# Front of a hybrid decoder layer: convolution tails copied by ScalarE, memory keys among the first pass' blocks, gates, decays and masks at other slots

### What is the reference?

```python
z = rmsnorm(x, g_mix) @ w_in            # blocks: x, gelu gate, u, v, o, and 8 gate columns
xc, tail = causal_conv(xr, conv_state, w, b)     # width 4; tail = last 3 inputs, an output
r, i = sigmoid(xc @ w_a + b_a), sigmoid(xc @ w_x + b_x)
a = exp(-8 * r * softplus(-lam))
h_t = a * h_{t-1} + sqrt(1 - a*a) * (i * xc)              # RG-LRU
uc = silu(causal_conv(u, ...)); q, k = uc @ w_q, uc @ w_k # mLSTM, chunks of 128
# per chunk: scores * exp(dmat - m_t), inter-chunk weight exp(inter - m_t), C and n carried on
mk, mv = rmsnorm(mem) @ w_mk, rmsnorm(mem) @ w_mv         # memory keys and values, outputs
```

### What was edited?

- The first x block's loads: the first weight block waits for the fifth piece of x, the second for the eighth (before: none and the fourth).
- The first block's products take both halves of x (six banks) and two of three gate banks (banks 6 and 7); the third gate bank follows.
- The last 3 columns are copied from PSUM by ScalarE into `xt0`/`ut0` and `xt1`/`ut1`, where VectorE copied them (`tail_x`, `tail_u`); the convolution's heads are copied or zeroed by VectorE in `conv` and `diagonals`.
- Memory keys go after slots 5, 11 and 15 of rounds 1 to 3; the staging of mem, x and normed x at other slots; memory sums, second norm sum and the second pass' gate products and rows too.
- LRU gates one or two slots later, with their exponentials and root in functions of their own; the decays one chunk a slot at slots 18 to 21 (before all at 27), keys at 20 (26), masks at 23 of the round before (0 of the next), the products of the sample tokens copied by ScalarE (VectorE).
- Some stores of sample states are later in the sync engine's list.

```diff
 for _k in range(4):
-    STAGE_AT[(0, 11 + _k)] = [_k]
+    STAGE_AT[(1, _k)] = [_k]
+for _k, _s in enumerate((5, 7, 8, 10, 12, 14)):
+    STAGE_AT[(1, _s)] = [4 + _k]
...
 for _k in range(10):
-    STAGE_AT[(3, _k)] = [26 + _k]
+    STAGE_AT[(2, _k)] = [10 + _k]
+for _k in range(4):
+    STAGE_AT[(2, 12 + _k)] = [20 + _k]
+for _k in range(12):
+    STAGE_AT[(3, _k)] = [24 + _k]
+MK_AT = {(1, 5): 0, (1, 11): 1, (1, 15): 2, (2, 5): 3, (2, 11): 4, (2, 15): 5, (3, 5): 6, (3, 11): 7}
...
+        g0 = Ring([6, 7], TK)
...
             def pass0_slot(u, s):
-                if s == 5:
+                if s == 6:
                     lru_gates(acc0, 0, 2 * u)
-                if s == 13:
+                if s == 15:
                     lru_gates(acc0, 0, 2 * u + 1)
...
-                if (u, s) == (0, 15):
+                if (u, s) == (1, 4):
                     mem_sums(acc0)
-                if (u, s) == (2, 0):
+                if (u, s) == (2, 11):
                     norm_sum(1)
+                if (u, s) == (3, 13):
+                    e.wait_ge(DVE.sem, DVE.at("xn", 1, 15))
+                    for ti in range(3):
+                        gate_products(acc0, 1, ti, xn1)
+                if (u, s) in MK_AT:
+                    mem_keys(acc0, MK_AT[(u, s)])
...
-                    columns(acc0, "u", (0, u, j, ti), slot, xn0, j, ti, *((ACT, "u", 0, u, j, ti) if ti < 2 else (DVE, "mtail", 0, u, j)))
+                    columns(acc0, "u", (0, u, j, ti), slot, xn0, j, ti, ACT, "u", 0, u, j, ti)
...
                 t = e.activation(xrb[:, j, 4 + t0:4 + t0 + n], PS[:, b, 0:n], AF.Copy)
-                if q == 0 and ti == 2:
-                    t = e.activation(xrS[:, 2 * u + j, :], PS[:, b, n:n + NS], AF.Copy)
+                if ti == 2:
+                    dst, m = ((xt0, n + NS), (xt1, n))[q]
+                    t = e.activation(dst[:, 2 * u + j, :], PS[:, b, n - 3:m], AF.Copy)
...
-            e.wait_ge(PE.sem, PE.at("mk", 7))
-            e.wait_ge(DVE.sem, DVE.at("mk", 7))
-            for t in out_mem:
-                e.wait_ge(t.sem, t.at("mk"))
-            gate_rows(acc, 1)
...
             def conv(ring, q, u, j):
                 cg = 2 * u + j
-                if j == 0:
-                    e.wait_ge(ACT.sem, ACT.at("x", q, u, j, 2))
+                e.wait_ge(ACT.sem, ACT.at("x", q, u, j, 2))
                 step()
+                if q == 1:
+                    e.tensor_copy(xrb[:, j, 1:4], xt0[:, cg, 0:3]).then_inc(DVE.sem, DVE.up())
...
-            def tail_u(ring, q, u, j):
-                e.wait_ge(ACT.sem, ACT.at("u", q, u, j, 2))
-                step()
-                e.tensor_copy(ub[:, j, 1:4], mtail[:, 2 * u + j, :]).then_inc(DVE.sem, DVE.up())
-                step()
-                e.tensor_copy(mtail[:, 2 * u + j, :], PS[:, ring.bank(("u", q, u, j, 2)), 327:330]).then_inc(DVE.sem, DVE.up("mtail", q, u, j))
...
             def pass0_slot(u, s):
+                if s == 1 and u > 0:
+                    lru_state(0, 2 * u - 1)
                 if s == 2:
-                    tail_x(acc0, 0, u, 0)
                     conv(acc0, 0, u, 0)
-                if s == 5:
-                    tail_x(acc0, 0, u, 1)
-                if s == 7:
+                if s == 8:
+                    diagonals(0, u, 0)
+                if s == 9:
                     lru_state(0, 2 * u)
+                    diagonals(0, u, 1)
                     conv(acc0, 0, u, 1)
...
             def mixer_slot(u, s):
                 if u > 0:
-                    if s == 0:
-                        masked(h)
...
+                    if s == 17:
+                        values_g(u, 0)
...
-                    if s == 27:
-                        values_g(u, 0)
+                    if s == 23:
                         keys_w(u, 0)
+                        masked(u)
...
             e.dma_start(out=wgb[:, :, :], in_=w_g_d).then_inc(in_g.sem, in_g.up(by=16))
+            e.wait_ge(in_x0[4].sem, in_x0[4].at())
             load_h(0)
-            e.wait_ge(in_x0[3].sem, in_x0[3].at())
+            e.wait_ge(in_x0[7].sem, in_x0[7].at())
             load_h(1)
```

More of the change, by code:

```diff
@@ L382, in build_program @@
         for u in range(4):
[L383 to L387, removed]
+            for s, nm, b in ((5, "x", u), (11, "u", 8 + u), (15, "v", 12 + u)):
+                plan_h((nm, 0, u), w_in_d[b])
+                if (u, s) in MK_AT:
+                    plan_h(("mk", MK_AT[(u, s)]), w_mk_d[MK_AT[(u, s)]])
         plan_h(("ge", 0), w_in_d[4])
@@ L457, in norm_sum, with gate_products @@
                     e.matmul(PS[:, b, 0:n], onesf[:, :], src[:, t0:t0 + n], start=True, stop=True).then_inc(PE.sem, PE.up("xr", q, ti))
+            def gate_products(ring, q, ti, xn_):
+                t0, n = TM[ti]
+                b = take_in(ring, ("g", q, ti), ACT, "g", q, ti)
+                for c in range(16):
+                    t = e.matmul(PS[0:36, b, 0:n], wgb[:, c, :], xn_[:, c, t0:t0 + n], start=c == 0, stop=c == 15)
+                t.then_inc(PE.sem, PE.up("g", q, ti))
             def columns(ring, name, key, slot, xn_, j, ti, of, *mark):
@@ L573, in tensor_program @@
             slot, hi = h_in(("x", 0, 0))
-            gb = [take_in(acc0, ("g", 0, ti), ACT, "g", 0, ti) for ti in range(3)]
-            xb = [take_in(acc0, ("x", 0, 0, 0, ti), *((ACT, "x", 0, 0, 0, ti) if ti < 2 else (DVE, "rtail", 0, 0, 0))) for ti in range(3)]
+            xb = [take_in(acc0, ("x", 0, 0, j, ti), ACT, "x", 0, 0, j, ti) for j in range(2) for ti in range(3)]
+            gb = [take_in(g0, ("g", 0, ti), ACT, "g", 0, ti) for ti in range(2)]
             for c in range(16):
                 e.wait_ge(DVE.sem, DVE.at("xn", 0, c))
-                for ti, (t0, n) in enumerate(TM):
+                for j in range(2):
+                    for ti, (t0, n) in enumerate(TM):
+                        t = e.matmul(PS[:, xb[j * 3 + ti], 0:n], slot[:, c, j * 128:(j + 1) * 128], xn0[:, c, t0:t0 + n], start=c == 0, stop=c == 15)
+                        if c == 15:
+                            t.then_inc(PE.sem, PE.up("x", 0, 0, j, ti))
+                for ti in range(2):
+                    t0, n = TM[ti]
                     t = e.matmul(PS[0:36, gb[ti], 0:n], wgb[:, c, :], xn0[:, c, t0:t0 + n], start=c == 0, stop=c == 15)
@@ L581, in tensor_program @@
                         t.then_inc(PE.sem, PE.up("g", 0, ti))
[L582 to L585, removed]
+            PE.note("h", hi)
+            gate_products(acc0, 0, 2, xn0)
             for u in range(4):
-                slot, hi = h_in(("x", 0, u))
+                if u > 0:
+                    slot, hi = h_in(("x", 0, u))
                 for s in range(6):
                     j, ti = divmod(s, 3)
-                    if u > 0 or j > 0:
-                        columns(acc0, "x", (0, u, j, ti), slot, xn0, j, ti, *((ACT, "x", 0, u, j, ti) if ti < 2 else (DVE, "rtail", 0, u, j)))
-                    if s == 5:
-                        PE.note("h", hi)
+                    if u > 0:
+                        columns(acc0, "x", (0, u, j, ti), slot, xn0, j, ti, ACT, "x", 0, u, j, ti)
+                        if s == 5:
+                            PE.note("h", hi)
                     pass0_slot(u, s)
@@ L748, in mixer_slot @@
                 if u < 4:
[L749 removed]
+                    if s == 7:
                         lru_gates(acc, 1, 2 * u)
[L751 removed]
+                    if s == 15:
                         lru_gates(acc, 1, 2 * u + 1)
@@ L767, in mixer_slot @@
                     sample_sum("sq", sqS)
[L770 to L775, removed]
             first_states(3)
@@ L1070, in scalar_program, with gate_rows @@
             norm_factor_rows(0, ssum)
-            def gate_rows(ring, q):
+            def gate_rows(q):
                 for ti, (t0, n) in enumerate(TM):
                     e.wait_ge(PE.sem, PE.at("g", q, ti))
-                    b = ring.bank(("g", q, ti))
+                    b = (g0 if q == 0 and ti < 2 else acc0).bank(("g", q, ti))
+                    if q == 1 and ti == 0:
+                        e.wait_ge(PE.sem, PE.at("mk", 7))
                     e.activation(R_A[:, t0:t0 + n], PS[0:4, b, 0:n], AF.Identity, bias=prm[0:4, P_BI:P_BI + 1]).then_inc(ACT.sem, ACT.up())
@@ L1111, in copy_u @@
                 t = e.activation(ub[:, j, 4 + t0:4 + t0 + n], PS[:, b, 0:n], AF.Copy)
-                if q == 0 and ti == 2:
-                    t = e.activation(uS[:, 2 * u + j, :], PS[:, b, n:n + NS], AF.Copy)
+                if ti == 2:
+                    dst, m = ((ut0, n + NS), (ut1, n))[q]
+                    t = e.activation(dst[:, 2 * u + j, :], PS[:, b, n - 3:m], AF.Copy)
                 t.then_inc(ACT.sem, ACT.up("u", q, u, j, ti))
@@ L1178, in pass0_slot @@
                     first_values(u, s - 12)
-                if s == 5:
+                if s == 6:
                     lru_acts(acc0, 0, 2 * u)
-                if s == 13:
+                if s == 7:
```

(114 more changed lines are left out.)

91 lines of the change are left out of this document (41 added, 50 removed).

### Where does the old version spend its time?

The page is one execution under the profiler, slowest core; times in us unless marked ns, Lnnn a source line. Parts: engine busy times, 40 slices in busy tenths (PEclk is TensorE's granted clock), DMA queues, the critical chain, the costliest instruction groups (busy, mean ns, idle before and its releaser), DMA issues.

```text
span 2469.0 us, 37197 instructions; the slowest of 8 cores (2437.2 to 2469.0 us)
## 1 busy us (share of the span) xinstructions
PE 2092.8 (85%) x14360; PEld 1387.6 (56%) x14360; DVE 956.6 (39%) x1711; ACT 652.7 (26%) x1090; POOL 108.3 (4%) x198
## 2 busy tenths in 40 slices
PE   1877987797878753999886799999999999999993
PEld 0555655564646543666543366666666666666661
DVE  4735554425343432673321133333233333322235
ACT  3445534355343521331111132200120021002110
POOL 1000000000000000000000000000000000000000
PEclk9988988899989886999987899999999999999996
DMA  9465666454322287544789944667666666664425
GB/s 227 84 138 138 138 147 112 89 88 78 69 44 52 43 207 154 119 77 93 131 147 168 162 78 96 134 123 145 127 138 130 129 144 129 124 141 86 77 44 138
DMA packets 70957, 289.29 MB, mean 117 GB/s; under 512 B 13166, under 2 KB 26606, under 8 KB 47362
## 3 DMA queue, kind: packets, MB, share of 16 engines
q0 software_dynamic: 33440, 189.46, 45.0%
q1 hardware_dynamic: 37346, 97.45, 13.6%
HBM read 445.42 MB, written 31.18 MB: 193 GB/s over the span
## 4 chain that ended last, share of the span: by engine, by line
PE 70%; DMA 11%; DVE 9%; ACT 5%; issue 4%; DVEq 0%; SPq 0%; ACTq 0%; POOLq 0%
PE ps L1046 18%; PE ps L1027 18%; PE ps L463 8%; PE ps L878 5%; PE ps L1013 5%; PE ps L859 5%; PE ps L471 3%; DMA o_mv<-ost 3%; DMA stg<-xT 2%; DVE xc L1546 2%; DMA X<-xpT 1%; DMA hs<-cv 1%; PE ps L525 1%; DVE xc L1591 1%; DMA hs<-w_cq 1%
## 5 line engine op out<-in xcount | busy, mean ns | idle before, releaser
L1027 PE MATMUL ps<-hq,hs 128*128 128x347 bf16 (+1 forms) x3072 | 453.9, 311 | 0.0
L1046 PE MATMUL ps<-hG,hs 128*128 128x347 bf16 (+1 forms) x3072 | 453.8, 311 | 0.0
L463 PE MATMUL ps<-xn,hs 128*128 128x347 bf16 (+1 forms) x2256 | 374.7, 328 | 47.7 <-DVE rtail L1565 14.6
L1046 PEld LDWEIGHTS ps<-hG,hs 128*128 128x128 bf16 x3072 | 300.4, 98 | 152.7
L1027 PEld LDWEIGHTS ps<-hq,hs 128*128 128x128 bf16 x3072 | 300.4, 98 | 152.7
L463 PEld LDWEIGHTS ps<-xn,hs 128*128 128x128 bf16 x2256 | 228.7, 103 | 178.4 <-issue 53.9
L1466 ACT ACTIVATE hG<-tmp 128x347 bf16<-128x347 f32 (+1 forms) x192 | 94.5, 493 | 693.8 <-DVE tmp L2156 693.7
L2156 DVE SCALAR_TENSOR_TENSOR tmp<-ps,nsum 128x347 f32<-128x347 f32 (+1 forms) x192 | 99.4, 518 | 311.0 <-PE ps L1027 304.6
L2170 DVE TENSOR_TENSOR X<-X,ps 128x347 f32<-128x347 f32 x144 | 74.3, 516 | 228.0 <-PE ps L1046 228.0
L471 PE MATMUL ps<-hs,xn 128*128 128x256 bf16 x1024 | 127.2, 287 | 9.4 <-ACT uc L1124 6.0
L878 PE MATMUL ps<-hq,hs 128*128 128x347 bf16 (+1 forms) x768 | 119.8, 320 | 13.7 <-DMA hs<-w_cq 10.8
(11 more groups left out here) (365 smaller groups left out, 1924.3 us busy)
## 6 DMA issues: line engine op xcount, KB each, us to landing
hs<-w_in POOLq DMA_DIRECT2D x32, 1024.0 KB, 9.1
hs<-w_up POOLq DMA_DIRECT2D x32, 1024.0 KB, 10.3
hs<-w_down POOLq DMA_DIRECT2D x32, 1024.0 KB, 10.6
stg<-xT SPq DMA_DIRECT2D x32, 520.0 KB, 5.4
hs<-ck POOLq DMA_DIRECT2D x16, 1024.0 KB, 11.1
hs<-cv POOLq DMA_DIRECT2D x16, 1024.0 KB, 19.9
Ut<-s_C SPq DMA_DIRECT2D x32, 512.0 KB, 4.8
o_sC<-Ut SPq DMA_DIRECT2D x32, 512.0 KB, 8.4
```

What stands on the lines that cost most here:

```text
L463: t = e.matmul(PS[:, b, 0:n], slot[:, c, j * 128:(j + 1) * 128], xn_[:, c, t0:t0 + n], start=c == 0, stop=c == 15)
L1027: t = e.matmul(PS[:, b, 0:n], slot[:, c, j * 128:(j + 1) * 128], hq[:, c, t0:t0 + n], start=c == 0, stop=c == 15)
L1046: t = e.matmul(PS[:, b, 0:n], slot[:, c, j * 128:(j + 1) * 128], hG[:, c, t0:t0 + n], start=c == 0, stop=c == 15)
```

### How fast was the old version?

| | |
|---|---|
| median of three runs | 2472.3 us (2468.15 to 2473.7) |
| profiled execution, its own time | 2470.54 us |
| its span on the slowest core (core 2) | 2469.0 us (cores 2437.2 to 2469.0) |
| TensorE busy | 2092.8 us, 85% of the span |
| VectorE, ScalarE busy | 956.6 us (39%), 652.7 us (26%) |
| chain that ended last | PE 70%, DMA 11%, DVE 9%, ACT 5%, issue 4% |
| smaller waits of TensorE, 0 to 900 us | 8.4 for the copy of the first gate rows, 4.9 and 3.4 for the tails, 5.7 for the memory sums |

### What was expected?

Bound: TensorE's products plus its in-order stream's waits for VectorE and ScalarE. Removed waits of 33 + 18 + 8 + 8 + 6 + 4 = 77 us, 70% counted, gave 54 us: likeliest 2418 us, range 2385 to 2448.

### Faster or slower?

New time over old: 0.9906, so faster.

The kernel after takes 2446.74 us (median of 4 runs, 2444.21 to 2448.97); before, 2470.23 us in the same comparison. The ratio is 0.9906, interval 0.9884 to 0.9927: faster by 23.5 us, where 54 were forecast.

The account below looks back on a forecast made before the run.

Parts of the forecast that it names:

- the 77 us of waits: First 900 us: TensorE waits whose causes the change takes away, summed as 33 + 18 + 8 + 8 + 6 + 4.
- 70%: Share of the 77 us counted on as time, 54 us; silu and copy waits and staging loads take some.
- The memory sums: First pass: the memory sums leave the first round, so TensorE's wait of 5.7 us goes, say 6 us.
- Weighted values, 18 us: mLSTM heads: decay masks and weighted keys made before the head starts remove most of 21.4 us (gv), say 18.
- Tails, 33 us: Convolution tails: ScalarE saves them, banks no longer wait behind VectorE's convolution: 14.6, 9.7, 4.9 and 3.4 us, 33 us.
- First gate rows, 8 us: First pass: the first gate rows get banks of their own, saving 8 us of the table's 8.4.
- Diagonals, 8 us: TensorE's waits for the diagonals (diag): half of 15.6 us goes, 8 us.
- The start, 4 us: Kernel start: x loads with less beside it, so the 49.8 us before the first product shrink by some 4.
- Staging loads taken as neutral: Staging loads VectorE waits for in order stay, among more weight blocks, with less time; nothing taken off for them.
- That from 900 us on nothing changes: Kernel from 900 us on: the change has no effect there; no gain or loss counted.
- The clock: TensorE's granted clock, 0.83 in the stretch with gaps and 0.97 in the fullest, should not fall when gaps close.

### Why was the prediction wrong in size and right in direction?

**The outcome.** 2418 us was forecast, 2446.74 measured; the range of 2385 to 2448 holds it by 1.3 us. Faster was right, but the gain was 23.5 us and not 54: of the 77 us of waits that were to go, 70% were expected as time, and 31% came. The main source of the gain is the second pass, which fell from 486.6 to 443.9 us, above all because the RG-LRU's work stands at later slots: with these slots alone put back the pass took 469.4 us, and the kernel was no faster than before (2467.67 us, ratio 1.0001, interval 0.998 to 1.0022). What was missing is the first pass, which grew from 346.6 to 368.4 us: with the four stagings of the memory tokens alone put back into round 0 it took 343.4 us, and the kernel 2424.95.

**The memory sums: the step that failed most.** The prediction said that the memory sums leave the first round and that this saves 6 us. They stayed directly behind their own input: stagings at slots 0 to 3 of round 1, products at slot 4. Into those slots also fall a scan and a convolution of VectorE, so TensorE waited 21.2 us for 5.7 before. The step looked only at the slot that the sums leave, not at what stands on VectorE in front of the slot they come to. This one placement cost 25.0 us of the first pass (368.4 against 343.4) and about 22 us of the time.

**Weighted values, 18 us: right wait, wrong cause.** TensorE's 21.4 us of waits for the weighted values were put down to the late preparation of each head. With that preparation alone put back the second pass lost 6.3 us, and these waits did not return. The waits are those of a head's last pair of chunks, whose scaled values VectorE makes right behind the scan, output and convolution that stood at slot 7 (577.4 to 591.5 us before). After the change this work stands at slot 10 and the waits are gone; with all the RG-LRU's slots put back they are 20.1 us and the pass is 25.5 us longer. The list of waits named line and tile; the time stamps of the three waits would have told which chunk it was.

**Tails, 33 us: far too much.** TensorE's waits for VectorE's copies of the convolution tails were to vanish as time. Copied by VectorE again in the second pass, with the sample products, they cost 8.5 us there, against waits of 14.6 us for tails alone. In the first pass, with everything else placed as before, ScalarE's copies gave at most 3.0 us (346.6 to 343.6, the first block's own gate banks included) against waits of 7.5 to 19.6 us by core: the next wait behind, for VectorE's diagonals, took the rest (15.4 to 28.2 us on one core, 14.9 to 26.6 as a median). Here the wait behind a convolution on VectorE's in-order stream was moved, not removed, when only the small copy behind it went.

**First gate rows, 8 us: most of it was another wait.** The 8.4 us were taken as the copy of the first pass' gate rows and were to go because their products get banks of their own. The trace of before shows two waits in the sum, on the slowest core (start, duration, engine, line, operation, idle before):

```profile
78.13 4.15 PE L463 MATMUL ps<-xn,hs 128*128 128x347 bf16 x27 [2.03 <-ACT R_L L1077]
404.71 4.23 PE L463 MATMUL ps<-xn,hs 128*128 128x347 bf16 x16 [6.37 <-ACT R_L L1077]
```

Only the 2.03 us belong to the first gate rows; the 6.37 us are the second pass' rows, which the change makes earlier, in round 3 of the first pass. Banks of their own could give 2 us and not 8.

**Diagonals, 8 us: nothing of it seen.** The wait for them is gone from the list after, but no gain is left for it: with the memory stagings alone put back the first pass takes 343.4 us, with its whole placement put back, where the diagonals are waited for again, 343.6.

**The start, 4 us: right.** The first norm products begin at 43.5 us for 50.8 (medians), 7.3 us earlier; only the size was low. That it is the held back weight blocks that let x in sooner was not tried by itself.

**Staging loads taken as neutral: right for TensorE, though the loads did get later.** The fear was that more weight blocks beside them would hold them up. VectorE's waits for staged x did double in the first pass, from 15.9 to 32.8 us on one core, and fell to 26.4 us with only an eighth of the memory keys' weights loaded. But that run took 2446.2 us, the same as the kernel after, and 5.8 us less in the first pass; and with the old placement, where the waits for these loads are about as short as before (18.8 us on that core), the pass is no shorter than with the new one less the memory stagings (343.6 against 343.4 us). The loads still end two waits of TensorE, of 16.5 and 6.3 us, since a key product's bank is freed by VectorE only behind a staging that waits for its load.

**A wait that the prediction did not name.** That for the normed memory tokens, at 857 to 880 us after, grew from 7.5 to 20.8 us. Their load is issued after the last RG-LRU sum; that was 8.4 us before TensorE began to wait in the kernel before (880.4 against 888.8 us), and 1.0 us behind it after (858.3 against 857.3 us), since the sum went from slot 18 to 21 and TensorE came sooner. With the old slots it is 7.5 us again. So 13.3 of the second pass' 42.7 us are given back at once. That from 900 us on nothing changes holds within the scatter: the part from the output products on takes 1471.0 us before and 1471.9 after as a mean of the cores, which lie between 1464.6 and 1479.6 us.

**The clock.** It was not to fall when gaps close, and did not: 0.93 for 0.91 in the second pass, where TensorE's idle time fell, with TensorE busy 379.0 us for 389.2 on one core. In the first pass, where idle time grew, the mean went from 0.89 to 0.87. In the kernel after it was 0.75 over the 47 us that hold the wait for the memory sums (133 to 180 us) and 0.93 over the 50 us behind them. The Trainium skill, "TensorE: Matmul & The Clock Gate", section "HAM oscillation — how this bites in real kernels", states that idle gaps between matmuls let the clock drop; by that rule, the trace agrees. But the mean counts idle time too: at 0.87 the first pass' 1995 products kept TensorE busy 275.4 us, at 0.89 before 284.7. What the clock costs is read from the busy time of the same products, not from the mean.

### What carries over to other kernels?

With engines that walk the same slots in order, price a move by what stands on the producing engine between the old and the new slot, not by the wait at the old one: a product needs slots of distance from its inputs, and heavy work of the producing engine for something else must not fall between them. When a wait's releaser is a small instruction, look what stood in front of it on its engine, and for which of its repetitions it waited, before naming the cause; a summed wait can be two waits in two passes. And after a stage has become shorter, look at the loads whose issue hangs on its last step.

### What did the runs show that was not expected?

Seven eighths of eight 1 MB weight blocks taken out of the first pass, whose DMA share fell from 0.65 to 0.53 on core 7, changed the kernel's time by nothing (2446.2 against 2446.74 us) and the pass by 5.8 us, although each staging load landed sooner (4.4 for 5.9 us).

The part after the output products, which no edit touches, took a mean over the cores of 1471.0 us before, 1471.9 after and 1477.3 in the run with the memory stagings put back (medians 1468.4, 1472.3 and 1478.2). The cores of one execution differ by up to 13 us there, and each run has one profile; whether some 6 us of what the first pass gains are lost here stays open.
